# Stick-breaking attention: a head's value halves as one set of 128 weight columns, value products in two passes

### What is the reference?

```python
def sb_mixer(h, w_in, w_out):          # 16 heads of 64, sequence 1024, blocks of 128 queries
    q, k, v, g = jnp.split(h @ w_in, 4, axis=-1)
    ...
    z = jnp.einsum('bqhd,bkhd->bhqk', q[:, q0:k_end], k[:, :k_end]).astype(jnp.float32) * scale
    log_beta = jax.nn.log_sigmoid(z)
    log_1m_beta = jnp.where(strict, jax.nn.log_sigmoid(-z), 0.0)
    after = lax.cumsum(log_1m_beta, axis=3, reverse=True) - log_1m_beta
    a = jnp.where(strict, jnp.exp(log_beta + after), 0.0).astype(v.dtype)
    outs.append(jnp.einsum('bhqk,bkhd->bqhd', a, v[:, :k_end]))
    ...
    return (o * jax.nn.silu(g)) @ w_out
```

### What was edited?

The value projections of a pair are stored in one tile, per head as 128 neighbouring columns: high and low half for the first head, low and high for the second. One product with these 128 columns gives high x high and low x high of a head in the two row halves of a bank of its own (4 or 5); a second, 64 columns wide, adds the low half of a to the rows of the high half. After a half of the queries VectorE copies the low rows of each bank to the other row half and adds them, ahead of the gate. Bank 5 is no longer among the banks of the projections; the output projection takes banks 6, 7, 5 in turn. ScalarE and VectorE write the value halves in two instructions in place of one. The list of work stays in the same order. Two semaphores of another layer are also allotted at the top of the program in place of in the layer (not shown).

```diff
             self.k_hl = sb("k_hl", [P, 2, 2, T], F16)
             self.st_hi, self.st_lo = sb("st_hi", [P, T], F16), sb("st_lo", [P, T], F16)
-            self.v_hi, self.v_lo = sb("v_hi", [P, 2, TT, P], F16), sb("v_lo", [P, 2, TT, P], F16)
+            self.v = sb("v", [P, 2, TT, 4, SB_DIM], F16)
             self.sg = sb("silu_g", [P, 2, T], F32)
...
             self.al = [sb(f"al{i}", [P, 2, HALF], F16) for i in range(2)]
             self.yt = sb("yt", [P, HALF], F32)
+            self.low = sb("low_terms", [P, HALF], F32)
             self.from_here = sb("from_here", [P, P], F16)
...
             self.al_ready = sem("al_ready")
             self.pv_done = sem("pv_done")
+            self.low_ready = sem("low_ready")
+            self.pv_sums = sem("pv_sums")
             self.yt_ready = sem("yt_ready")
...
         for name in names:
             sec = "qkvg".index(name)
-            for it in L.slab(w_in[sec * self.PAIRS + p], 1024, [(name, (p, c)) for c in range(2)], [5, 6, 7]):
+            for it in L.slab(w_in[sec * self.PAIRS + p], 1024, [(name, (p, c)) for c in range(2)], [6, 7]):
                 out.append(it)
...
         for c in range(2):
             for k in range(KD):
-                last += L.slab(w_out[k], 1024, [("x", (k, c, True))], [5, 6, 7])
+                last += L.slab(w_out[k], 1024, [("x", (k, c, True))], [(6, 7, 5)[(c * KD + k) % 3]])
         early, last = L.open_early(L.cut(last, ("x",)), 2)
...
             if name == "x":
                 k, c, _ = payload
+                if L.units[n][3] == 5:
+                    pe.wait_ge(self.pv_sums, 2 * 2 * self.PAIRS)
                 pe.wait_ge(self.yl_ready, 2 * (L.share(n, part, KD)[-1] + 1))
...
                     L.wait_unit(pe, self.unit["v", p, c])
                 if self.halves_before(s) >= 1:
-                    pe.wait_ge(self.yt_ready, self.halves_before(s))
+                    pe.wait_ge(self.pv_sums, 2 * self.halves_before(s))
+                else:
+                    L.wait_unit(pe, self.unit["q", 0, 1])
             for h in range(2):
-                out = L.bank(4)[h * SB_DIM:(h + 1) * SB_DIM, off:HALF]
-                vh = self.v_hi[:, p % 2, j, h * SB_DIM:(h + 1) * SB_DIM]
-                vl = self.v_lo[:, p % 2, j, h * SB_DIM:(h + 1) * SB_DIM]
+                out = L.bank(4 + h)[:, off:HALF]
+                rows = slice(h * SB_DIM, (h + 1) * SB_DIM)
+                both = self.v[:, p % 2, j, 2 * h:2 * h + 2, :].rearrange("p b d -> p (b d)")
                 ah, al = self.ah[s % 2][:, h, off:HALF], self.al[s % 2][:, h, off:HALF]
-                pe.matmul(out, vh, ah, start=first, stop=False, skip_group_check=True)
-                pe.matmul(out, vl, ah, start=False, stop=False, skip_group_check=True)
-                mm = pe.matmul(out, vh, al, start=False, stop=last, skip_group_check=True)
+                pe.matmul(out, both, ah, start=first, stop=False, skip_group_check=True)
+                mm = pe.matmul(out[rows, :], self.v[:, p % 2, j, 3 * h, :], al, start=False, stop=last,
+                               skip_group_check=True)
             mm.then_inc(self.pv_done, 1)
...
                 self.split.dve(dve, n, self.st_hi[:, half], self.st_lo[:, half], self.scale_of(name))
             elif name == "v":
-                self.split.dve(dve, n, self.v_hi[:, p % 2, 4 * c:4 * c + 4, :].rearrange("p t d -> p (t d)"),
-                               self.v_lo[:, p % 2, 4 * c:4 * c + 4, :].rearrange("p t d -> p (t d)"), INV_W)
+                dve.wait_ge(self.split.hi_ready, self.split.order.index(n) + 1)
+                for h in range(2):
+                    low = dve.scalar_tensor_tensor(out=self.v_low(p, c, h), in0=self.v_sums(n, h), scalar=INV_W,
+                                                   in1=self.v_high(p, c, h), op0=ALU.mult, op1=ALU.subtract)
+                low.then_inc(L.acc_free[b], 1)
         elif kind == "gz":
...
         return self.sg[:, p % 2, c * HALF:(c + 1) * HALF]
+    def v_high(self, p, c, h):
+        return self.v[:, p % 2, 4 * c:4 * c + 4, 3 * h, :]
+    def v_low(self, p, c, h):
+        return self.v[:, p % 2, 4 * c:4 * c + 4, 1 + h, :]
+    def v_sums(self, n, h):
+        return self.L.bank(self.L.units[n][3]).rearrange("p (t h d) -> p t h d", t=4, h=2)[:, :, h, :]
     def scale_of(self, name):
...
         if n >= 1:
             dve.wait_ge(self.yl_ready, n)
-        dve.tensor_tensor(self.yt[:], self.L.bank(4), self.sg[:, p % 2, g * HALF:(g + 1) * HALF],
+        for h in range(2):
+            here, there = (slice(i * SB_DIM, (i + 1) * SB_DIM) for i in (h, 1 - h))
+            dve.tensor_copy(self.low[here, :], self.L.bank(4 + h)[there, :]).then_inc(self.low_ready, 1)
+        for h in range(2):
+            here = slice(h * SB_DIM, (h + 1) * SB_DIM)
+            dve.wait_ge(self.low_ready, 2 * n + h + 1)
+            dve.tensor_tensor(self.yt[here, :], self.L.bank(4 + h)[here, :], self.low[here, :],
+                              ALU.add).then_inc(self.pv_sums, 1)
+        dve.wait_ge(self.pv_sums, 2 * n + 2)
+        dve.tensor_tensor(self.yt[:], self.yt[:], self.sg[:, p % 2, g * HALF:(g + 1) * HALF],
                           ALU.mult).then_inc(self.yt_ready, 1)
...
                 if p >= 2:
                     act.wait_ge(self.pv_done, len(self.STEPS) * (p - 1))
-                self.split.act(act, n, self.v_hi[:, p % 2, 4 * c:4 * c + 4, :].rearrange("p t d -> p (t d)"), INV_W)
+                L.wait_acc(act, n + 1)
+                for h in range(2):
+                    high = act.activation(self.v_high(p, c, h), self.v_sums(n, h), ACT.Copy, scale=INV_W)
+                high.then_inc(self.split.hi_ready, 1)
         elif kind == "gz":
```

More of the change, by code:

```diff
@@ L1196, in __init__ @@
             self.ra_ready, self.rsum, self.rhi, self.rlo = sem("ra_ready"), sem("rsum"), sem("rhi"), sem("rlo")
-            self.stacked = [sem("stacked_even"), sem("stacked_odd")]
+            self.stacked = net.queries_staged
             self.s_ready, self.top_ready, self.neg_ready = sem("s_ready"), sem("top_ready"), sem("neg_ready")
@@ L2323, in __init__ @@
         self.w_lo_done = ctx.enter_context(nc.semaphore("w_lo_done"))
+        self.queries_staged = [ctx.enter_context(nc.semaphore(f"queries_staged{i}")) for i in range(2)]
         self.guests_from = 0
```

### Where does the old version spend its time?

One profiled execution on the slowest core, in us unless ns is written; L12 is line 12 of the kernel. 1 busy time (PEld: TensorE's weight loads), 2 busy tenths in 40 slices (PEclk: granted clock), 3 DMA queues, 4 the chain that ended last, 5 costly groups with the idle time before them and its releaser, 6 DMA issues. The chain is left out here.

```text
span 2637.1 us, 43259 instructions
## 1 busy us (share of the span) xinstructions
PE 2371.8 (90%) x17364; PEld 1342.9 (51%) x17364; DVE 1571.1 (60%) x2220; ACT 1350.4 (51%) x2029; POOL 463.5 (18%) x418
## 2 busy tenths in 40 slices
PE   8999988988788888889888899999998899999887
PEld 4666644444444444544444455555544346766443
DVE  5565565676556656656546566666666365657655
ACT  4433433445554454454433777777878444344342
POOL 0000111132012012011011233323223210101011
PEclk9999999998899999999989999999999899999989
DMA  3011112213333434433431211112120111111113
GB/s 114 31 35 41 33 33 72 80 54 71 88 71 82 85 68 86 82 73 90 82 83 56 63 50 43 47 49 57 49 57 25 64 59 41 41 33 34 40 48 120
DMA packets 197722, 160.31 MB, mean 61 GB/s; under 512 B 160115, under 2 KB 161395, under 8 KB 197525
## 3 DMA queue, kind: packets, MB, share of 16 engines
q1 hardware_dynamic: 193428, 153.35, 22.1%
q0 software_dynamic: 4096, 4.20, 0.6%
HBM read 98.79 MB, written 4.19 MB: 39 GB/s over the span
## 5 line engine op out<-in xcount | busy, mean ns | idle before, releaser
L240 PE MATMUL psum<-h_hi,w_hi 128*128 128x512 f16 x1128 | 432.7, 384 | 35.9 <-ACT mla_silu_g L285 18.6
L241 PE MATMUL psum<-h_lo,w_hi 128*128 128x512 f16 x1128 | 431.8, 383 | 0.0
L242 PE MATMUL psum<-h_hi,w_lo 128*128 128x512 f16 x1128 | 431.4, 382 | 0.0
L2343 DVE SCALAR_TENSOR_TENSOR w_lo<-wf,w_hi 128x1024 f16<-128x1024 f32 (+3 forms) x194 | 231.4, 1201 | 137.5 <-ACT w_hi L2338 137.3
L256 PE MATMUL psum<-w_hi,h_hi 128*128 128x128 f16 x1504 | 256.9, 220 | 0.0
L257 PE MATMUL psum<-w_lo,h_hi 128*128 128x128 f16 x1504 | 256.6, 219 | 0.0
L258 PE MATMUL psum<-w_hi,h_lo 128*128 128x128 f16 x1504 | 256.6, 219 | 0.0
L1619 ACT ACTIVATE ssum<-psum,mla_neg_top 128x128 f32<-128x128 f32 (+7 forms) x128 | 94.7, 740 | 297.1 <-DVE mla_neg_top L1526 297.1
L1097 POOL TENSOR_TENSOR sb_al<-sb_zc,sb_ah 128x256 f16<-128x256 f32 (+2 forms) x96 | 166.2, 1731 | 373.1 <-ACT sb_ah L1062 373.1
L2338 ACT ACTIVATE w_hi<-wf 128x1024 f16<-128x1024 f32 (+3 forms) x194 | 187.1, 975 | 37.5 <-PE psum L242 18.3
L240 PEld LDWEIGHTS psum<-h_hi,w_hi 128*128 128x128 f16 x1128 | 111.3, 99 | 157.1 <-issue 39.7
(11 more groups left out here) (320 smaller groups left out, 5874.4 us busy)
## 6 DMA issues: line engine op xcount, KB each, us to landing
wf<-in_gla_out SPq DMA_DIRECT2D x32, 512.0 KB, 3.5
wf<-in_sb_in SPq DMA_DIRECT2D x32, 512.0 KB, 3.5
wf<-in_mla_out SPq DMA_DIRECT2D x20, 512.0 KB, 3.8
wf<-in_gla_v SPq DMA_DIRECT2D x16, 512.0 KB, 3.5
wf<-in_gla_g SPq DMA_DIRECT2D x16, 512.0 KB, 3.5
wf<-in_mla_gate SPq DMA_DIRECT2D x16, 512.0 KB, 3.7
wf<-in_sb_out SPq DMA_DIRECT2D x16, 512.0 KB, 3.5
xT<-in_x_T SPq DMA_DIRECT2D x16, 256.0 KB, 4.7
```

Of the source, the lines that this page charges most:

```text
L240: pe.matmul(out, wh[:, w], act_hi[:, k, tok], start=(i == 0), stop=False)
L241: pe.matmul(out, wh[:, w], act_lo[:, k, tok], start=False, stop=False)
L242: mm = pe.matmul(out, wl[:, w], act_hi[:, k, tok], start=False, stop=(i == last))
L2343: dve.scalar_tensor_tensor(out=self.w_lo[s % Layer.NSPLIT][:, 0:cols], in0=self.wf[s % Layer.NLOAD][:, 0:cols], scalar=W_SCALE, in1=self.w ...
```

### What were the times without the change?

| | |
|---|---|
| time, median of 3 runs (us) | 2641.67 (2639.49 to 2642.42) |
| time of the profiled execution (us) | 2638.96 |
| its span (us) | 2637.1 |
| mean granted clock of TensorE | 0.965 |
| PE, DVE, ACT, POOL busy over the span | 90%, 60%, 51%, 18% |
| first and last value product start at (us) | 1472.8, 2063.5 |
| PE, DVE, ACT busy of the 60 us from 1740 | 58.49, 38.01, 46.77 |
| the same of the 60 us from 1980 (last pair) | 48.19, 37.15, 47.77 |

### What was predicted before the run?

TensorE was taken to bound the stick-breaking layer, idled most by waiting for VectorE's subtraction. Terms of 15.6 + 10 + 26 = 52 us, cut to 45 us for existing waits, gave 2687 us, range 2662 to 2712.

### Did it help?

New time over old: 1.029, so slower.

The change made the kernel slower: 2716.66 us (median of 4 runs, 2713.3 to 2721.03) against 2640.58 us, a ratio of 1.029 with a 95% interval of 1.0272 to 1.0309. That is 76 us more.

A forecast was written before the change was run, and what follows sets the result against it.

The forecast's parts named there:

- The six products took only three slots: Stick-breaking layer, TensorE: a step's six value products start in pairs, 0.77 us for all six.
- TensorE's part: Value products in the stick-breaking layer: 15.6 us for one more slot plus 10 us for switching column widths.
- the fourth slot: Value products: nothing pairs afterwards, so four slots against three, 0.216 us more per full step, 15.6 us in all.
- changes of width: Value products switch between 64 and 128 columns four times a step, not twice: up to 19 us, half counted, 10 us.
- VectorE's added work: End of each half: two copies and two additions ahead of the gate product, 2.7 us more, 16 times, 43 us.
- TensorE has some filler there: At the halves' ends filler hides part of VectorE's 2.7 us, so 1.6 us a time count, 26 us.
- The 32.1 us: Stick-breaking layer: the carry products' wait for VectorE's subtraction, taken as what idles TensorE most.
- The two banks in place of three: Narrower choice of accumulators: should cost about nothing.
- Some falls into waits that exist already: Whole sum: part of the 52 us is absorbed by existing waits, leaving 45 us.

### Why the prediction had the direction right and the size too small

Forecast were 2687 us, 45 us more than before; measured were 2716.66 us, 76 us more. The main cause of the 76 us is VectorE's work at the end of each half of the queries. Two copies and two additions of 64x512 from PSUM stand ahead of the gate product, in the list of an engine whose next operation, a subtraction, TensorE waits for. Put alone into the kernel before, they took it from 2640.43 to 2689.98 us, 49.6 us. The second cause is the order of the four value products: with the additions left out, the changed kernel took 2665.21 us, 24.8 us over the kernel before. The two together make 74.4 us.

The profiled executions split both parts into time in which TensorE is busy and time in which it is idle (us; idle is the span less the busy time):

| kernel | span | TensorE busy | idle |
|---|---|---|---|
| before | 2637.1 | 2371.8 | 265.3 |
| as changed | 2719.2 | 2426.2 | 293.0 |
| as changed, additions left out | 2662.9 | 2409.5 | 253.4 |
| before, with the additions alone | 2690.8 | 2388.5 | 302.3 |

- **The six products took only three slots: right.** The fewer instructions promised a gain that wasn't there, since the two heads' 64-column products had run side by side. Four products in the order wide, narrow, wide, narrow took 1.36 us a full step from the start of the product ahead, against 0.92. With both wide ones first, the narrow ones paired again and the kernel took 2691.07 us, 25.6 us less than as changed. The Trainium skill, "TensorE: Matmul & The Clock Gate", section "What picks the tile position", has the output's start partition choose the column tile; the runs agree, as the narrow products that write rows 0 to 63 and 64 to 127 start together where no wide one lies between.
- **TensorE's part was put at 26 us (15.6 for the fourth slot, 10 for changes of width): near the 24.8 us measured, but by luck, since two errors cancel.** The changes of width cost their full 0.1 us each, not half. Starts were 0.31 to 0.34 us apart where an unchanged width gives 0.22. Over the 96 steps the products took about 36 us more, an estimate from their start times, and TensorE's busy time rose by 37.7 us. Against that, some of the longer products filled waits: the idle time fell by 11.9 us with the additions left out. The Trainium skill, "TensorEngine Tiling (Array Packing)", section "Key Properties", says that changing the tiling mode drains TensorE; by that rule each of the four changes costs something, and the trace agrees with its 0.1 us.
- **VectorE's added work, 2.7 us sixteen times: right in size.** The block grew from 0.69 to 3.58 us, 2.89 us more, and the start of the subtraction moved back by 3.0 us against the block's start. An operation on 64 rows of 512 took 0.69 us, no less than one on 128 rows.
- **The step that failed: of these 2.7 us only 1.6 a time were counted, 26 us, as "TensorE has some filler there".** Measured, 49.6 us over sixteen halves is 3.1 us a time, about twice the term. The filler was there, but it was already used up: in the kernel before, the product that needs the subtraction started 0.05 to 0.06 us behind its end after a first half, later than its turn, and 0.33 to 0.34 us behind it after a second, in its turn. So of a block of 3 us at most 0.34 us could hide. With the additions alone, TensorE stood dry at 15 of the 16 places, for 2.57 to 3.25 us, where it had stood dry at none.
- **A wait was read for more than it was.** The 32.1 us called the most idle time of TensorE are the waits of its weight loads; its products waited 16.4 us for the subtraction, and at other steps than the ends of the halves. They say nothing of the room at the place where the block was added.
- **A term that was missing: TensorE's clock.** In the changed kernel, after a dry stretch of 2.55 us behind six filler products, products over 512 queries started 0.42 us apart instead of 0.22, until about 1648.6 us, with a granted clock of 0.74 and 0.69 in two stretches of 3 us, a mix of its two levels, 1.2 and 2.4 GHz. With the additions alone, TensorE's busy time rose by 16.7 us with the same products, and its mean granted clock fell from 0.965 to 0.958; with them left out, six full pair stages kept 1.00. So the lower clock had at most 16.7 of the 53.7 us between these two spans; this is an estimate, since a product behind a dry stretch also counts as busy for its full duration. The Trainium skill, "TensorE: Matmul & The Clock Gate", section "What's actually happening", gives 1.2 and 2.4 GHz as the two states; the spacing in the trace agrees.
- **The two banks in place of three would cost nothing: right.** In the kernel before alone they gave 2640.25 us against 2640.43.
- **"Some falls into waits that exist already, so 45 us" of 52: right in kind, too small, and outweighed.** The waits took 11.9 us of TensorE's part. Of VectorE's part they took some too: 43.5 us of new dry time stood at the ends of the halves, and the idle time rose by 37.0.

A further reading of mine fell later: that the additions cost by their place alone. With the whole block put behind the subtraction the kernel took 2702.28 us, just 14.4 us less. The weight loads' wait for the subtraction fell from 64.2 to 34.9 us, and that for the logarithms' low half rose from 4.3 to 22.0 us. VectorE is busy only 62 to 63% of a pair's stage, but a step needs it at several points of one chain, so a block of 3.6 us in a step of some 7 us held up one of them in both places tried. How much less a finely spread block would cost stays open.

### What carries over to other kernels?

Count matrix products by their start times, not by number or duration: products on different column halves may already share a slot, and one that needs all columns between two halves keeps them apart. Before giving work to an engine with idle time, look in the place itself: how long before the bottleneck needs it is the result of that engine ready? Only so much of an added block is hidden (here at most 0.34 of 3 us). A total of idle time or of waits over the whole layer doesn't tell it, and moving the block a place along mostly moved the wait here. If products of mixed width are needed, put those of one width together.

### What did the runs show of the hardware that was not expected?

- A change between 128 and 64 columns cost TensorE about 0.1 us each time, at full clock (0.31 to 0.34 us between starts, against 0.22), and over 128 queries too: those products started 0.15 to 0.18 us apart, where filler products of 128x128, all of one width, go at 0.06.
- The six products of the kernel before are listed three for one head, then three for the other, and yet started in pairs of one line, at 1752.82, 1753.06 and 1753.27.
- A dry stretch of 2.55 us was followed by products at half rate, though not every such stretch was: one pair's stage kept a granted clock of 1.00 with dry stretches of 2.55 and 2.71 us at its halves' ends.
